# First loads and transposes of x ahead of the small vectors; last norm as a factor per token at the evictions

### What does this kernel compute?

```python
def rmsnorm(x, g):
    xf = x.astype(jnp.float32)
    y = xf * lax.rsqrt(jnp.mean(xf * xf, axis=-1, keepdims=True) + EPS)
    return (y * g.astype(jnp.float32)).astype(x.dtype)
...
def mixing_block(h, ...):
    z = h @ w_in                                   # 2048 x 5120, split in five
    ...                                            # conv, RG-LRU scan, gated short conv, two norms
    y = jnp.concatenate([rg_out, sc_out], axis=-1) @ w_out
...
    def trunk(x, conv_state, h_state, sc_state, mem_keys, mem_values):
        for l in range(DEPTH):                     # DEPTH = 1
            y, c, hh, sc = mixing_block(rmsnorm(x, norm_mix[l]), ...)
            x = x + y
            x = x + cross_attention(rmsnorm(x, norm_xattn[l]), mem_keys[l], mem_values[l],
                                    xa_w_q[l], xa_w_o[l])
            x = x + hier_moe(rmsnorm(x, norm_moe[l]), ...)      # top-1 group of 4, top-2 of 4 experts
        return (rmsnorm(x, norm_final), ...)
```

### What does the change do?

The loads of the small vectors move from ScalarE's queue to SyncE's, behind those of `x` and ahead of `w_in`. TensorE turns the first block of `x` first and `pack` after it, and the units of PSUM and the events change places with them. GpSimd waits for the first group of `h` sums before its second weight tile. At the end DVE multiplies each block of `xT` by its gain right after the residual addition, and TensorE turns these products as they come. The squares are summed by four column groups, turned into a column per token by three matmuls of one column, and the square root and reciprocal are taken on 128 x 3 values; they come in as the scale of the evictions into `y_nat`. The square root's table is loaded ahead of the squares.

```diff
@@ -68,7 +68,7 @@
     _t += _c
 
 UNIT, _u = {}, 0
-for _n, _c in (("pack", 1), ("x", 1), ("h", 3), ("x_rest", 2), ("w_in", 8), ("mem", 2), ("gates", 2),
+for _n, _c in (("x", 1), ("pack", 1), ("h", 3), ("x_rest", 2), ("w_in", 8), ("mem", 2), ("gates", 2),
                ("w_mid", 4), ("gates_b", 2), ("w_last", 8),
                ("w_k", 3), ("mix_stat", 1), ("w_k_last", 1), ("states", 1), ("w_out", 8), ("w_q", 8),
                ("values", 8), ("heads", 2), ("w_o", 8), ("router", 1), ("h_tok", 3),
@@ -77,9 +77,9 @@
     _u += _c
 
 EVENT, _e = {}, 0
-for _n, _c in (("pack", 1), ("x", 1), ("h", 3), ("x_rest", 2), ("mem", 2), ("gates", 4), ("mix_stat", 2),
+for _n, _c in (("x", 1), ("pack", 1), ("h", 3), ("x_rest", 2), ("mem", 2), ("gates", 4), ("mix_stat", 2),
                ("states", 1), ("xattn_stat", 2), ("router", 1), ("h_tok", 1), ("logits", 1), ("h_tok_rest", 2),
-               ("places", 1), ("pick_0", 1), ("moe", 6), ("final_stat", 2), ("y", 3)):
+               ("places", 1), ("pick_0", 1), ("moe", 6), ("final_sum", 1), ("y_0", 1), ("final_stat", 1), ("y_rest", 2)):
     EVENT[_n] = _e
     _e += _c
 
@@ -195,6 +195,7 @@
         uc, _ = cut(0, GB, UO)
         wbd = kv_stage[:, :, :, :].rearrange("p a b c -> p (a b c)").rearrange("p (a b c) -> p a b c", a=2, b=GB)
         sq_res, _ = cut(DB * T, DB, T)
+        sq_final, _ = cut(0, DB, T)
 
         qT = hT
         h_res, at = cut(0, DB, T)
@@ -250,6 +251,7 @@
                        tiles[:, 15360:17408], ring[:, 2, :], ring[:, 3, :]]
         value_pair_sums = h_flat[:, 4096:4608].rearrange("p (j n) -> p j n", j=2)
         value_both_sums = pair_sums[:, :, :].rearrange("p j n -> p (j n)")[:, 0:TW].rearrange("p (j n) -> p j n", j=2)
+        final_rstd = consts[:, 4:7]
         rstd_flat = rstd[:, :, :].rearrange("p a n -> p (a n)")
         diag = rstd_flat[:, 0:3 * P].rearrange("p (c n) -> p c n", c=3)
         mean_sq, token_rstd = rstd_flat[:, 400:408], rstd_flat[:, 408:416]
@@ -272,6 +274,8 @@
         x_loaded = [sem(f"x_loaded{c}") for c in range(3)]
         mem_loaded, pack_loaded, wbd_loaded, wr_loaded = map(
             sem, ("mem_loaded", "pack_loaded", "wbd_loaded", "wr_loaded"))
+        final_root_loaded, final_sum_out, final_root, final_rstd_ready = map(
+            sem, ("final_root_loaded", "final_sum_out", "final_root", "final_rstd_ready"))
         squared, mean_root, diag_ready, mem_diag_ready = map(sem, ("squared", "mean_root", "diag_ready", "mem_diag_ready"))
         first_queries_ready = sem("first_queries_ready")
         xattn_root, logits_in, stat_out, token_root, token_rstd_ready = map(
@@ -445,6 +449,21 @@
             for c in range(2):
                 sp.dma_start(x_nat[:, c, :], a["x_prompt"][0, c * P:(c + 1) * P, :]).then_inc(x_loaded[c], 16)
             sp.dma_start(x_nat[0:NB * ST, 2, :], a["x_sample"].rearrange("b t d -> (b t) d")).then_inc(x_loaded[2], 16)
+
+            for name, rows in (("norm_mix", 2), ("norm_xattn", 2), ("norm_mem", 2), ("norm_moe", 2), ("rg_conv_w", CW),
+                               ("rg_conv_b", 1), ("rg_b_a", 1), ("rg_b_x", 1), ("rg_lambda", 1), ("sc_conv_w", SW),
+                               ("norm_rg_out", 1), ("norm_sc_out", 1), ("state_rglru_conv", NB * (CW - 1)),
+                               ("state_rglru_h", NB), ("state_sconv", NB * (SW - 1)), ("norm_final", 2)):
+                src = a[name]
+                if name == "norm_final":
+                    src = src.rearrange("(r c) -> r c", c=RG)
+                elif name.startswith("norm") and rows == 2:
+                    src = src[0].rearrange("(r c) -> r c", c=RG)
+                elif name in ("state_rglru_conv", "state_sconv"):
+                    src = src[0].rearrange("b r c -> (b r) c")
+                elif len(src.shape) == 3:
+                    src = src[0]
+                sp.dma_start(pack[ROWS[name]:ROWS[name] + rows, :], src).then_inc(pack_loaded, 16)
 
             def load_mem_and_gates():
 
@@ -661,6 +680,8 @@
                     step.leave(pairs - first)
 
             for j in range(8):
+                if j == 1:
+                    pool.wait_ge(h_ready, 1)
                 sum_tile("w_in", j)
             sum_matrix("w_in", 5, 1)
             for name in ("w_k", "w_out", "w_q", "w_v"):
@@ -692,9 +713,6 @@
                 t.then_inc(unit_done, 1)
 
             pe.wait_ge(consts_set, 6)
-            pe.wait_ge(pack_loaded, 16 * 16)
-            turn(UNIT["pack"], lambda b: pack[0:NROWS, b * P:(b + 1) * P], NROWS, GB)
-
             def turn_x(u, c):
 
                 rows = P if c < 2 else NB * ST
@@ -710,6 +728,8 @@
                 m.then_inc(unit_done, 1)
 
             turn_x(UNIT["x"], 0)
+            pe.wait_ge(pack_loaded, 16 * 16)
+            turn(UNIT["pack"], lambda b: pack[0:NROWS, b * P:(b + 1) * P], NROWS, GB)
             for c in range(3):
                 rows = P if c < 2 else NB * ST
                 pe.wait_ge(diag_ready, c + 1)
@@ -1166,41 +1186,52 @@
             with pe.Fori(0, n_loops) as i:
                 pair(i, False)
             pair(n_loops, True)
+            pe.wait_ge(high_banks_out, plus(4, n_loops, 4))
+
+            u = UNIT["final_stat"]
+            own_tokens = (P, P, NB * ST)
+
+            def turn_final(c, blocks):
+
+                rows = own_tokens[c]
+                for b in blocks:
+                    m = nc.tensor.transpose(bank(UNIT["y"] + c, b // 4)[0:rows, b % 4 * P:(b % 4 + 1) * P],
+                                            hT[:, b, c * P:c * P + rows], ident[:, :])
+                return m
+
+            def sum_squares(g):
+
+                pe.wait_ge(squares_ready, 9 + g + 1)
+                for k in range(4 * g, 4 * g + 4):
+                    c = 32 * (k % 4)
+                    m = mm(bank(u, 0)[c:c + 32, 0:T], mean_d[:, :], sq_final[:, k, :], start=(k < 4), stop=(k >= DB - 4))
+                return m
+
+            for g in range(3):
+                pe.wait_ge(h_ready, 4 * HREADY["final"] + g + 1)
+                turn_final(0, range(4 * g, 4 * g + 4))
             pe.wait_ge(low_banks_out, plus(4, n_loops, 4))
-            pe.wait_ge(high_banks_out, plus(4, n_loops, 4))
-
-            stat("final_stat", [(mean_d, hT, range(DB), T)], squares_ready, (9, 3, 0))
+            for g in range(4):
+                m = sum_squares(g)
+            m.then_inc(unit_done, 1)
+            pe.wait_ge(h_ready, 4 * HREADY["final"] + 4)
+            turn_final(0, range(12, DB)).then_inc(unit_done, 1)
+            turn_final(1, range(4, DB))
+            pe.wait_ge(final_sum_out, 1)
             for c in range(3):
-                rows = P if c < 2 else NB * ST
-                u = UNIT["y"] + c
-                start_unit(pe, u)
-                for b in range(DB):
-                    if c == 0 and b % 4 == 0:
-                        pe.wait_ge(h_ready, 4 * HREADY["final"] + b // 4 + 1)
-                    m = nc.tensor.transpose(bank(u, b // 4)[0:rows, b % 4 * P:(b % 4 + 1) * P],
-                                            hT[:, b, c * P:c * P + rows], ident[:, :])
-                m.then_inc(unit_done, 1)
+                m = mm(bank(u, 0)[0:own_tokens[c], 384 + c:385 + c], stat_sum[:, c * P:c * P + own_tokens[c]], ones[:, 0:1],
+                       start=True, stop=True)
+            m.then_inc(unit_done, 1)
+            pe.wait_ge(final_root, 1)
+            turn_final(1, range(4)).then_inc(unit_done, 1)
+            read_out(pe, UNIT["y"])
+            turn_final(2, range(DB)).then_inc(unit_done, 1)
 
 
         @block.scalar
         def _(act):
             fn, copy = nc.scalar.activation, nc.scalar.copy
 
-
-            for name, rows in (("norm_mix", 2), ("norm_xattn", 2), ("norm_mem", 2), ("norm_moe", 2), ("rg_conv_w", CW),
-                               ("rg_conv_b", 1), ("rg_b_a", 1), ("rg_b_x", 1), ("rg_lambda", 1), ("sc_conv_w", SW),
-                               ("norm_rg_out", 1), ("norm_sc_out", 1), ("state_rglru_conv", NB * (CW - 1)),
-                               ("state_rglru_h", NB), ("state_sconv", NB * (SW - 1)), ("norm_final", 2)):
-                src = a[name]
-                if name == "norm_final":
-                    src = src.rearrange("(r c) -> r c", c=RG)
-                elif name.startswith("norm") and rows == 2:
-                    src = src[0].rearrange("(r c) -> r c", c=RG)
-                elif name in ("state_rglru_conv", "state_sconv"):
-                    src = src[0].rearrange("b r c -> (b r) c")
-                elif len(src.shape) == 3:
-                    src = src[0]
-                act.dma_start(pack[ROWS[name]:ROWS[name] + rows, :], src).then_inc(pack_loaded, 16)
 
             act.wait_ge(consts_set, 6)
             fn(mean_sq[:, 7:8], consts[:, 0:1], ACT.Sqrt)
@@ -1237,11 +1268,6 @@
             act.wait_ge(lam_in, 1)
             fn(small[:, 1, :], small[:, 0, :], ACT.Exp, scale=-1.0)
             fn(consts[:, 2:3], consts[:, 1:2], ACT.Exp).then_inc(lam_exp, 1)
-
```

(66 more changed lines are left out.)

### What does the profiler show before the change?

One profiled execution on the slowest core, in us unless ns is written; L12 is line 12 of the kernel. 1 busy time (PEld: TensorE's weight loads), 2 busy tenths in 40 slices (PEclk: granted clock), 3 DMA queues, 4 the chain that ended last, 5 costly groups with the idle time before them and its releaser, 6 DMA issues.

```text
span 1559.9 us, 24563 instructions
## 1 busy us (share of the span) xinstructions
PE 1482.5 (95%) x9970; PEld 1162.9 (75%) x9970; DVE 560.4 (36%) x1028; ACT 182.8 (12%) x323; POOL 651.3 (42%) x498
## 2 busy tenths in 40 slices
PE   5999999999989999999999899879999999999995
PEld 5999999998889999987777799754454554544534
DVE  3346578749555242121112513311221221212205
ACT  4101321000000010023222000210000000000002
POOL 6477588879967677734453577000000000000000
PEclk8999999999999999999999999879999999999998
DMA  7344335445544444547888245629999999999971
GB/s 243 112 159 151 97 131 162 152 151 197 179 151 148 161 154 145 189 163 282 317 309 294 97 151 186 283 99 421 397 396 423 397 422 396 398 422 378 395 299 61
DMA packets 106117, 377.05 MB, mean 242 GB/s; under 512 B 12421, under 2 KB 12421, under 8 KB 76290
## 3 DMA queue, kind: packets, MB, share of 16 engines
q1 hardware_dynamic: 103648, 371.39, 63.1%
q10 hardware_dynamic: 2402, 4.71, 0.9%
HBM read 369.30 MB, written 6.77 MB: 241 GB/s over the span
## 4 chain that ended last, share of the span: by engine, by line
PE 91%; DVE 5%; ACT 2%; DMA 1%; issue 1%; ACTq 0%; DVEq 0%
PE ps L756 38%; PE ps L1087 14%; PE ps L813 13%; PE ps L1135 7%; PE ps L1149 4%; PE ps L1065 4%; PE ps L881 2%; PE ps L708 1%; PE ps L1104 1%; PE ps L899 1%; PE ps L889 1%; PE ps L947 1%; DMA A<-in_norm_final 1%; PE ps L1073 1%; PE ps L920 0%
## 5 line engine op out<-in xcount | busy, mean ns | idle before, releaser
L756 PE MATMUL ps<-hT,tiles 128*128 128x144 f32 x1792 | 295.5, 288 | 8.9 <-ACT kv_stage L1306 3.2
L756 PE MATMUL ps<-A,tiles 128*128 128x144 f32 x1792 | 264.1, 288 | 7.3 <-DVE mT L1517 4.0
L756 PEld LDWEIGHTS ps<-hT,tiles 128*128 128x128 f32 x1792 | 251.6, 191 | 10.7 <-issue 3.7
L756 PEld LDWEIGHTS ps<-A,tiles 128*128 128x128 f32 x1792 | 239.1, 191 | 8.5 <-issue 4.9
L647 POOL TENSOR_TENSOR tiles<-tiles 128x512 f32<-128x512 f32 x88 | 117.4, 1334 | 194.3 <-DMA tiles<-in_w_in 83.8
L1087 PE MATMUL ps<-tiles,A 128*64 128x512 f32 x576 | 171.2, 601 | 1.3 <-DVE A L2008 1.3
L756 PE MATMUL ps<-tiles 128*128 128x144 f32 x960 | 171.1, 287 | 0.0
L756 PEld LDWEIGHTS ps<-tiles 128*128 128x128 f32 x960 | 140.3, 191 | 0.0
L813 PE MATMUL ps<-tiles,mT 128*128 128x256 f32 x512 | 133.5, 383 | 4.1 <-ACT kv_stage L1306 4.1
L1536 DVE COPY pair_sums<-ps 128x144 f32<-128x144 f32 x44 | 13.5, 308 | 322.3 <-PE ps L756 322.3
L650 POOL TENSOR_TENSOR tiles<-tiles 128x512 f32<-128x512 f32 x88 | 122.1, 1388 | 0.0
(11 more groups left out here) (325 smaller groups left out, 1753.4 us busy)
## 6 DMA issues: line engine op xcount, KB each, us to landing
tiles<-in_expert_w_down SPq DMA_DIRECT2D x56, 1024.0 KB, 10.0
tiles<-in_w_in SPq DMA_DIRECT2D x40, 1024.0 KB, 5.1
tiles<-in_expert_w_gate SPq DMA_DIRECT2D x40, 1024.0 KB, 11.3
A<-in_expert_w_up SPq DMA_DIRECT2D x32, 1024.0 KB, 9.4
tiles<-in_expert_w_up SPq DMA_DIRECT2D x32, 1024.0 KB, 12.6
tiles<-in_xa_w_k SPq DMA_DIRECT2D x16, 1024.0 KB, 5.1
tiles<-in_w_out SPq DMA_DIRECT2D x16, 1024.0 KB, 5.1
tiles<-in_xa_w_q SPq DMA_DIRECT2D x16, 1024.0 KB, 5.1
```

Of the source, the lines that this page charges most:

```text
L756: return mm(one(u + mp, x, TH), w[:, kp, mp, :], rhs, start=(first and g == 0 and kp == 0), stop=(g == 3 and kp == 1), skip_group_check=True)
```

### How fast was the old version?

| | us |
|---|---|
| median of 3 | 1561.07 |
| the profiled execution's own time | 1561.65 |
| its span in the trace | 1559.9 |
| TensorE busy with matmuls | 1482.5 (95%) |
| small loads issued on ScalarE's queue | 0.81 to 6.67 |
| first four w_in tiles issued on SyncE's queue | 2.27 to 5.90 |
| first weight sum on GpSimd (1.27 a step, four a tile) | 16.78 |
| first projection matmul | 38.39 |
| last scatter product ends | 1532.89 |
| last store issued | 1556.24 |

### What was expected?

The prediction took TensorE to bound most of the span, with time won only before the first projection and behind the last scatter. About 10.4 us of head and 7.5 us of tail, 18 of 1561.07, gave 1543 us, range 1537 to 1550.

### Faster or slower?

Change in run time: -0.18%.

The change took 1559.01 us, median of 20 runs (1557.31 to 1563.1), against 1562.36 us for the kernel before in the same rounds (1556.31 to 1565.52). The ratio of the two is 0.9982, with a 95% interval of 0.9974 to 0.999: about 3 us faster, where 18 were forecast.

The account below looks back on a forecast made before the run.

Parts of the forecast that it names:

- about 10.4 us at the start of the kernel: Head, before the first projection: about 7.5 us from x first plus 2.9 us from holding GpSimd back.
- 7.5 us at its end: Tail, behind the last scatter: 11 us of serial norm work removed, less 3.6 us of later residual additions.
- holding GpSimd back until they are done wins about three times that difference: Head: the first sums of h cost 0.46 us a step instead of 1.41 without GpSimd beside them, winning 2.9 us.
- the first half: Head: the sums of h said to cost 1.41 us a step beside GpSimd's weight sums, 0.46 us otherwise.
- It should catch up: Head: GpSimd's tile costs four steps of about 1.3 us, less than TensorE needs for a tile.
- Its way to the slower side: Small loads delay w_in over 5 us, TensorE awaits weight sums, later additions eat the tail: 1565 us; slower 0.02.
- follow at 12 to 13: Head: transposes of the small vectors run at 12 to 13 us, after x's first block at about 8 to 11.5.
- about 7.5 us won: Head: with x turned first, the scaled transposes start near 12.5 us instead of 20.3.
- the delay by the gains: Tail: gains between residual additions, at 0.44 us each, push the last addition back by up to 3.6 us.

### Why was the prediction wrong?

The forecast was 1543 us, 18 us less than before: about 10.4 us at the start of the kernel and 7.5 us at its end. Measured were 1559.01 us. The range of 1537 to 1550 us missed it by 9 us. The direction was right, but only because the 8.5 us won at the end outweighed a loss at the start, where 10.4 us of gain were forecast.

**The main cause.** Holding GpSimd back until the first group of h sums is done costs about 7.6 us, where the forecast booked a gain of 2.9. With this wait alone added to the kernel before, it took 1568.57 us against 1560.93 (ratio 1.0055, 1.0035 to 1.0074). With it alone taken out of the change, the kernel took 1551.55 us instead of 1559.01. By the ratios to the kernel before, which allow for the different rounds, the two are 8.6 and 5.6 us, so the cost is some 6 to 9 us. Together with the 2.9 us of gain that didn't come, the hold accounts for about 10.5 of the 16 us that the forecast missed. The other 7.5 us were booked for turning x first and weren't seen (below), and the new norm gave 1 us more than forecast: 17 us, which is 16 within the intervals.

**The step that failed: "holding GpSimd back until they are done wins about three times that difference".** The forecast looked at the first four of sixteen sums only (it called them the first half; three of the sixteen were slow before). They did fall from 1.4 to 0.46 us each. But GpSimd's twelve remaining steps were only moved: from 22 to 38 us, where nine of them ran before DVE had a sum to do, to 32 to 49 us, where DVE is what TensorE waits for. Beside GpSimd a sum of h takes 1.40 to 1.53 us, one for each step of GpSimd, so eleven sums cost about 1 us more each, where three had done so before. The copy of the last block of x out of PSUM stands in DVE's order behind all sixteen. The sums began 3.4 us earlier, and the copy still ran at 47.92 us instead of 43.23, which is 8.1 us for eight more slow sums. TensorE, which had begun 5 us earlier, stood still for 11.57 us before the second half of its first tile (and then ran at the lower clock for a few us, as the kernel before had done at its first matmuls). The Trainium skill says in "SBUF — State Buffer", section "Who interferes with whom", that a DVE instruction with two inputs in SBUF contends with a GpSimd instruction that reads SBUF. The Trainium skill's page "SBUF — State Buffer" adds in its section "Summary: rules for kernel authors" that the second to issue blocks until the first has finished. The trace agrees: a sum takes 0.46 us alone and 1.42 us beside a GpSimd step of 1.43 us, and the two engines take turns, one sum for each step.

**"It should catch up" was right and beside the point.** GpSimd's tiles did keep ahead of TensorE: the waits of TensorE up to 110 us name DVE and ScalarE, none a weight sum. The forecast checked the lateness of GpSimd and never the lateness of DVE. Its way to the slower side named the weight sums too. The true way back was DVE's queue: with the copy moved up behind the second group of sums the 11.57 us vanished, but DVE reached the next banks late as well, TensorE waited 8.02 us there, and the kernel took 1555.79 us.

**The second step that failed: the vectors "follow at 12 to 13", "about 7.5 us won".** The vectors landed at 14.98 us, 0.56 us earlier than before. Going ahead of w_in hardly sped them up: during their transfer the DMA engines were fully busy, at 143 to 195 GB/s. Turning x first still brought the scaled transposes from 20.26 to 16.23 us, 4.0 us instead of the forecast 7.5. The rest of the gain was then lost further on: with the hold taken out, the copy that frees the banks ran at 43.10 us and with the start of the kernel unchanged at 43.18 us, and these two kernels took 1551.55 and 1552.42 us, the same within their spread. In both, GpSimd's steps end near 38 us (38.6 and 37.8), and ten or twelve quick sums and the copy follow. Read from these traces, what bounds the second half of TensorE's first tile when GpSimd isn't held back is the end of GpSimd's four tiles, and these start when w_in's first tile lands (its first sum began at 16.6 to 17.5 us in all six kernels), not when x does. No run moved w_in alone, so this bound is argued and not shown. The forecast took the start of the projection for the thing to move; it should have followed the chain to the second unit of PSUM.

**The end: right, and a little better than forecast.** Forecast were 7.5 us. The new norm alone gave 1552.42 us against 1560.93, 8.5 us (ratio 0.9949, 0.9934 to 0.9965), and 9.1 us in the traces. The mis-sized term was the delay by the gains, booked as up to 3.6 us from the old pass's 0.44 us a block. The new form takes 0.30 us a block (1.21 us for four), and half of it fits into gaps: the last addition came 1.7 us later against the product's scale.

The sum of the measured parts: -8.5 us by the norm, +7.6 by the hold and about 0 by loads and transposes makes -0.9 us; the whole change measured -3.4 us. The 2.5 us between them are no more than the intervals of the two runs that the sum is made of (0.0016 and 0.002 of 1561 us either way, 2.4 and 3.0 us). The traces suggest where they lie. With the hold, GpSimd's twelve steps start when the first sums of h are done, and these do come earlier with x first: the copy out of PSUM ran at 47.92 us in the change and at 51.63 us with the hold alone. So turning x first takes back up to 3.7 us of what the hold costs, and is worth nothing without it.

### What carries over to other kernels?

A wait that keeps one engine off another's back doesn't remove the collision, it moves it. Count all the steps of both engines, and look at what the later place holds up: here twelve GpSimd steps, beside which eleven sums of DVE took about 1 us more each. When an engine in a chain is delayed, follow everything behind it in its order, above all copies that free PSUM banks; the first wait that ends last may be in the second unit of work, not in the first. A norm whose gain commutes with a transpose can be split, gain by feature before it and factor per token at the eviction, and its serial tail then shrinks from passes over all columns to a few values.

### What did the runs show of the hardware that was not expected?

- The slowdown of DVE beside GpSimd is nearly independent of DVE's size. A 128 x 8 step that takes about 0.18 us alone took 1.13 to 1.20 us beside GpSimd, about as much more as a sum of h (0.46 to 1.42 us). Seven such steps in a row took 5.24 us instead of 1.37, as four of them stood beside a step of GpSimd.
- GpSimd pays little in the same overlap: beside sums of h its steps take 1.36 to 1.49 us instead of 1.27.
- While sixteen loads of rows (4 to 96 KB each) were under way, the DMA engines went from 438 to 143 GB/s at about the same busy share (1.04 and 0.93); no run without these loads shows that they alone are the cause. They took until 14.98 us from an issue between 2.21 and 7.56 us, with w_in behind them in their queue. From a queue beside that of w_in they had taken until 15.54 us.
